# A decoder layer on eight cores: cache tiles as bf16 by casting DMAs, the shifted cache by DRAM copies alone

### What is the reference?

```python
h = rms_norm(x, norm_pre)
z = einsum('btd,de->bte', h, w_in)              # q | k | v | gate_attn | conv a | conv b | gate_conv
att = attend(q, k, v)                           # dilated windows (128,1), (512,4), (2048,16)
c = silu(layer_norm(depthwise_conv(a * sigmoid(b))))
c = einsum('btc,ce->bte', c, conv_pw_w) + conv_pw_b
mix = concatenate([att * silu(g_att), c * silu(g_conv)])
y = einsum('bte,ed->btd', mix, w_out)
out = x + rms_norm(y, norm_post)
# sampled sequences, buf = cache_kv (32, 2048, 2, 12, 128), float32
k_all = concatenate([buf[:, :, 0], k]);  v_all = concatenate([buf[:, :, 1], v])
new_kv_sample = concatenate([buf, kvs], axis=1)[:, 4:]    # the cache moved up by 4 rows
```

### What was edited?

The slots hold bf16, half the bytes each: 18 at first, 26 with those added late. A tile is loaded by a DMA that casts, issued by GpSimd instead of SyncE. TensorE reads the slots directly; the two casting steps and their buffers are gone, and a slot comes free when the value product has read it. Nothing is stored from the slots. The DRAM to DRAM copies cover all 2044 rows of each sequence, 48 rows (576 KB) at a time, 43 per sequence, 172 in all, and are contiguous; the pace of the copies is set anew.

```diff
-    kv32 = [tile(f"kv32_{i}", 512, at=a).rearrange("p (x c) -> p x c", x=2) for i, a in enumerate(slot_at)]
-    k16 = tile("k16", 1024, BF16, at=95744)...
-    v16 = tile("v16", 1024, BF16, at=97792)...
+    slot_at = [89600 + 1024 * i for i in range(10)] + ...          # 26 slots
+    kv16 = [tile(f"kv16_{i}", 512, BF16, at=a).rearrange("p (x c) -> p x c", x=2) for i, a in enumerate(slot_at)]
-    bg = [(b, g) for b in range(4) for g in range(0, 96, 4)]
+    bg = [(b, r0) for b in range(4) for r0 in range(0, 2044, 48)]
-            copy_rate(14000)
+            copy_rate(8000)       # from the ninth tile of x on
-    copy_rate(22500)
+    copy_rate(10700)              # the six head pairs
-    copy_rate(11800)
+    copy_rate(7400)               # gate of the conv group
-    M += [ln(0), lambda: copy_rate(12000), ...
+    M += [ln(0), lambda: copy_rate(10000), ...    # last conv taps, output
-    slots_of = [[0, 1, 2, 3, 4, 5, 6]] * 4 + [[0, 1, 2, 5, 6], [0, 1, 2, 7, 8, 9, 10]]
+    slots_of = [[*range(18)]] * 4 + [[*range(10), *range(14, 18)], [*range(10), *range(18, 26)]]
+            i = min(slots_of[p], key=lambda i: slot_used[i])       # the slot unused for longest
     def value(b, u):
...
-                v16_free = (s.pe,)
+                for t in s.tiles:
+                    slot_free2[t.i] = (s.pe,)
+                    del busy[t.i]
+                load_tiles()
-        def stores(b, u): ...
-        def casts(b, u): ...
-                out += [first, trans(b, u), score(b, u)]
+                out += [trans(b, u), score(b, u)] if last is None else [last, trans(b, u), score(b, u)]
     def blocks(d, at, shift):
-        b, g = at
-        return bass.AP(d.tensor, (b * 2048 + 16 * g + shift) * 3072, [[1152, 32], [16 * 3072, 4], [1, 1152]])
+        b, r0 = at
+        n = 1152 if r0 + 48 <= 2044 else 24 * (2044 - r0)
+        return bass.AP(d.tensor, (b * 2048 + r0 + shift) * 3072, [[n, 128], [1, n]])
     # SyncE: "dload" (kv32 <- ckv) and "dstore" (kvs <- kv32) are gone
     # TensorE, "dtrans"
-      e.wait_ge(s.cast)
-      for k in range(s.n):
+      for k, t in enumerate(s.tiles):
+          e.wait_ge(t.load)
           for x in range(2):
-              ins = h.transpose(..., k16[:, k, 128 * x:128 * x + 128], identb)
+              ins = h.transpose(..., kv16[t.i][:, 0, 128 * x:128 * x + 128], identb)
     # ScalarE and VectorE: "dcast" is gone
     # GpSimd
+            elif s.kind == "dload":
+                e.wait_all(s.need)
+                if t.ct > 2:
+                    h.dma_start(out=kv16[t.i], in_=src).then_inc(t.load[0], 16)
+                else:
+                    for x in range(2):
+                        h.dma_start(out=kv16[t.i][:, x, :], in_=strided(ckv_d, t, x, 0, 0, 32)).then_inc(t.load[0], 16)
```

More of the change, by code:

```diff
@@ L232, in build @@
     o_mx = o_mix - R0
-    slot_at = [89600, 91648, 93696, o_mx + 16640, o_mx + 18688, o_mx + 20800, o_mx + 22848] + [o_hc + 16384 + 2048 * i for i in range(4)]
-    kv32 = [tile(f"kv32_{i}", 512, at=a).rearrange("p (x c) -> p x c", x=2) for i, a in enumerate(slot_at)]
-    k16 = tile("k16", 1024, BF16, at=95744).rearrange("p (k c) -> p k c", k=4)
-    v16 = tile("v16", 1024, BF16, at=97792).rearrange("p (k c) -> p k c", k=4)
+    slot_at = [89600 + 1024 * i for i in range(10)] + [o_mx + a + 1024 * i for a in (16640, 18752, 20800, 22912) for i in range(2)] + [o_hc + 16384 + 1024 * i for i in range(8)]
+    kv16 = [tile(f"kv16_{i}", 512, BF16, at=a).rearrange("p (x c) -> p x c", x=2) for i, a in enumerate(slot_at)]
     kts = tile("kts", 1024, BF16, at=99840).rearrange("p (k h t) -> p k h t", k=4, h=2)
@@ L282, in build @@
     d_ts = [G(f"d_ts{i}", 16) for i in range(2)]
-    d_kl = [G(f"d_kl{i}", 16) for i in range(11)]
-    d_ks = [G(f"d_ks{i}", 16) for i in range(11)]
+    d_kl = [G(f"d_kl{i}", 16) for i in range(26)]
     d_wo = [G(f"d_wo{i}", 16) for i in range(2)]
@@ L291, in build @@
         G("pe_" + n) for n in "cp x proj kt ks s nd ccr ut conv ln pw dt ds dv y".split())
-    a_sq, a_sd, a_hT, a_ev, a_st, a_th, a_kt, a_P, a_ad, a_ut, a_cf, a_cq, a_lsd, a_t, a_y4, a_kts, a_pts, a_s4, a_v16 = (
-        G("a_" + n) for n in "sq sd hT ev st th kt P ad ut cf cq lsd t y4 kts pts s4 v16".split())
+    a_sq, a_sd, a_hT, a_ev, a_st, a_th, a_kt, a_P, a_ad, a_ut, a_cf, a_cq, a_lsd, a_t, a_y4, a_kts, a_pts, a_s4 = (
+        G("a_" + n) for n in "sq sd hT ev st th kt P ad ut cf cq lsd t y4 kts pts s4".split())
     v_cp, v_rs, v_hb, v_hT, v_hth, v_cast, v_g, v_kt, v_s, v_an, v_rec, v_mix = (
@@ L297, in build @@
         G("v_" + n) for n in "u uf up D s1 q1 mean m2 var rstd xa xn ca cmix".split())
-    v_ts, v_k16, v_sps, v_acc, v_fin, v_yo, v_red, v_y = (G("v_" + n) for n in "ts k16 sps acc fin yo red y".split())
+    v_ts, v_sps, v_acc, v_fin, v_yo, v_red, v_y = (G("v_" + n) for n in "ts sps acc fin yo red y".split())
     p_set, p_rs4 = (G("p_" + n) for n in "set rs4".split())
@@ L625, in row_free @@
     def row_free(hd):
-        return sum((slot_free2[i] for i in {8: (3, 4), 9: (3, 4), 10: (5, 6), 11: (5, 6)}.get(hd, ())), ())
+        return sum((slot_free2[i] for i in {8: (10, 11, 12, 13), 9: (10, 11, 12, 13), 10: (14, 15, 16, 17), 11: (14, 15, 16, 17)}.get(hd, ())), ())
     def attention(p):
@@ L724, in build @@
     kq_free[2] = x_end
-    slot_free2.update({i: x_end for i in range(7)})
+    slot_free2.update({i: x_end for i in range(18)})
     hth = add("hth", ev=x_ev[16])
@@ L737, in build @@
     later = []
-    slots_of = [[0, 1, 2, 3, 4, 5, 6]] * 4 + [[0, 1, 2, 5, 6], [0, 1, 2, 7, 8, 9, 10]]
+    slots_of = [[*range(18)]] * 4 + [[*range(10), *range(14, 18)], [*range(10), *range(18, 26)]]
+    slot_used = [0] * 18 + [10000] * 8
     ORDER = (3, 4, 5, 6, 0, 1, 2)
@@ L742, in build @@
         for n, (b, ct) in enumerate((b, ct) for b in range(4) for ct in ORDER):
-            CTL.append(Step("tile", p=p, b=b, ct=ct, i=slots_of[p][n % len(slots_of[p])]))
+            i = min(slots_of[p], key=lambda i: slot_used[i])
+            slot_used[i] = 100 * p + n + 1 if p < 5 else 20000 + n
+            CTL.append(Step("tile", p=p, b=b, ct=ct, i=i))
     busy = {}
@@ L756, in load_tiles @@
             asked[0] += 1
-    k16_free = v16_free = kts_free = sps_free = ()
+    kts_free = sps_free = ()
     acc_free = ()
@@ L778, in cache_steps @@
         hold["ts"] = BI[p]
[L780 to L797, removed]
         def trans(b, u):
             def f():
-                nonlocal k16_free
                 bb, _ = pj.next()
-                s = add("dtrans", n=len(hold["tiles", b, u]), b=bb, cast=hold["cast", b, u].k[-1], free=kts_free)
+                s = add("dtrans", tiles=hold["tiles", b, u], b=bb, free=kts_free)
                 s.pe = pe_dt.next()
@@ L806, in f @@
                 s.need = bank(bb, s.out)
-                k16_free = (s.pe,)
                 hold["kts", b, u] = s.out
-                load_tiles()
             return f
@@ L834, in f @@
             def f():
-                nonlocal v16_free, acc_free
+                nonlocal acc_free
                 bb, _ = pj.next()
                 sc = hold["s", b, u]
-                s = add("dvalue", p=p, b=b, u=u, bank=bb, s=sc, cast=hold["cast", b, u].v[-1], ksn=D[2 * p].ks, free=acc_free)
+                s = add("dvalue", p=p, b=b, u=u, bank=bb, s=sc, tiles=hold["tiles", b, u], ksn=D[2 * p].ks, free=acc_free)
                 s.pe = pe_dv.next()
@@ L986, in build @@
             hTc_free = (pe_proj.now(), v_hth.now())
-            slot_free2.update({i: hTc_free for i in range(7, 11)})
+            slot_free2.update({i: hTc_free for i in range(18, 26)})
             load_tiles()
@@ L1036, in build @@
     weave(F, (rest, 0, 0.5), (later, 0, 1))
-    cache_end = (v_k16.now(), a_v16.now(), pe_dt.now(), pe_ds.now(), pe_dv.now(), v_acc.now(), v_sps.now(), a_kts.now(), a_pts.now(), v_fin.now(), *(g.now() for g in d_ks))
+    cache_end = (pe_dt.now(), pe_ds.now(), pe_dv.now(), v_acc.now(), v_sps.now(), a_kts.now(), a_pts.now(), v_fin.now())
     mix_end = (v_mix.now(), v_an.now(), a_ad.now(), v_rec.now())
@@ L1205, in build @@
     M += [taps[cc](2) for cc in range(4)]
-    M += [ln(0), lambda: copy_rate(12000), taps[0](1), taps[1](1), taps[2](1), taps[3](1)]
+    M += [ln(0), lambda: copy_rate(10000), taps[0](1), taps[1](1), taps[2](1), taps[3](1)]
     M += [gp_load, out_begin]
@@ L1220, in build @@
     assert not bg, len(bg)
-    outs = [d_kvs, *d_ks, d_cc, d_convl, d_convs, *d_st, *d_yo]
+    outs = [d_kvs, d_cc, d_convl, d_convs, *d_st, *d_yo]
     def blocks(d, at, shift):
-        b, g = at
-        return bass.AP(d.tensor, (b * 2048 + 16 * g + shift) * 3072, [[1152, 32], [16 * 3072, 4], [1, 1152]])
+        b, r0 = at
+        n = 1152 if r0 + 48 <= 2044 else 24 * (2044 - r0)
+        return bass.AP(d.tensor, (b * 2048 + r0 + shift) * 3072, [[n, 128], [1, n]])
     def strided(d, t, x, shift, g0, g1):
@@ L1253, in sync_program @@
```

(22 more changed lines are left out.)

### Where does the old version spend its time?

The page is one execution under the profiler, slowest core; times in us unless marked ns, Lnnn a source line. Parts: engine busy times, 40 slices in busy tenths (PEclk is TensorE's granted clock), DMA queues, the critical chain, the costliest instruction groups (busy, mean ns, idle before and its releaser), DMA issues.

```text
span 1170.3 us, 24271 instructions; the slowest of 8 cores (1134.4 to 1170.3 us)
## 1 busy us (share of the span) xinstructions
PE 1026.7 (88%) x8712; PEld 667.1 (57%) x8712; DVE 495.6 (42%) x908; ACT 419.9 (36%) x840; POOL 201.6 (17%) x353
## 2 busy tenths in 40 slices
PE   4698978969979899989997979979987899999996
PEld 2476546656557667676676747766553544444442
DVE  3345223534344343534353424534243546574333
ACT  4356324423434234433443234423331312443111
POOL 2004310024001420043002500133010111111110
PEclk9799998989989999999998989989997999999999
DMA  9769996999878998899989988999998859469998
GB/s 234 180 207 248 222 201 190 223 244 226 212 193 202 292 224 237 223 264 227 218 230 232 245 198 246 227 223 240 217 183 212 205 130 167 119 182 221 241 232 214
DMA packets 148378, 252.44 MB, mean 216 GB/s; under 512 B 17283, under 2 KB 117475, under 8 KB 144116
## 3 DMA queue, kind: packets, MB, share of 16 engines
q0 software_dynamic: 32080, 108.07, 45.6%
q1 hardware_dynamic: 102469, 128.79, 39.6%
q10 hardware_dynamic: 13712, 14.04, 4.0%
HBM read 214.92 MB, written 122.07 MB: 288 GB/s over the span
## 4 chain that ended last, share of the span: by engine, by line
DMA 41%; PE 32%; SPq 14%; DVE 5%; issue 4%; ACT 2%; ACTq 0%; DVEq 0%; POOL 0%; POOLq 0%
DMA kvs<-kv 28%; PE bank L1319 14%; PE bank L1316 7%; SPq L1274 6%; DMA xr<-xo 4%; DMA kv<-ckv 4%; PE bank L1448 4%; SPq L1263 3%; DMA wbf<-win 2%; PE bank L1511 2%; SPq L1260 2%; DMA y<-yo 2%; SPq L1270 2%; SPq L1251 1%; PE bank L1410 1%
## 5 line engine op out<-in xcount | busy, mean ns | idle before, releaser
L1319 PE MATMUL bank<-hTo,wbf 128*128 128x512 bf16 (+1 forms) x1728 | 289.6, 318 | 3.7 <-DVE sg L1675 3.0
L1319 PEld LDWEIGHTS bank<-hTo,wbf 128*128 128x128 bf16 x1728 | 129.3, 99 | 136.2 <-issue 22.7
L1316 PE MATMUL bank<-wbf,hTo 128*128 128x256 bf16 x1536 | 187.2, 283 | 10.2 <-DMA wbf<-win 9.0
L1316 PEld LDWEIGHTS bank<-wbf,hTo 128*128 128x128 bf16 x1536 | 154.2, 102 | 34.6 <-issue 11.6
L1928 POOL DMA_DIRECT2D kvs<-ckv x96 | 53.7, 560 | 574.8 <-PE bank L1319 259.2
L1776 DVE SCALAR_TENSOR_TENSOR bank<-bank,Tt 128x512 f32<-128x512 f32 (+2 forms) x132 | 84.7, 648 | 86.6 <-PE bank L1340 43.5
L1617 ACT ACTIVATE Pt<-bank 128x512 bf16<-128x512 f32 (+2 forms) x132 | 73.8, 559 | 99.2 <-DVE bank L1776 96.1
L1650 ACT ACTIVATE v<-kv 128x256 bf16<-128x256 f32 x168 | 61.0, 413 | 93.9 <-DMA kv<-ckv 88.2
L1316 PE MATMUL bank<-wbf,hTc 128*128 128x256 bf16 x768 | 93.4, 283 | 0.0
L1319 PE MATMUL bank<-hTc,wbf 128*128 128x512 bf16 x384 | 87.9, 383 | 1.4 <-DVE hTc L1745 1.1
L1476 PE MATMUL bank<-identb,k 128*128 128x128 bf16 x336 | 30.1, 236 | 61.2 <-DVE k L1847 61.1
(11 more groups left out here) (165 smaller groups left out, 1291.6 us busy)
## 6 DMA issues: line engine op xcount, KB each, us to landing
kvs<-ckv POOLq DMA_DIRECT2D x96, 576.0 KB, 9.7
wbf<-win POOLq DMA_DIRECT2D x60, 512.0 KB, 10.9
kv<-ckv SPq DMA_DIRECT2D x96, 256.0 KB, 8.1
kvs<-kv SPq DMA_DIRECT2D x96, 256.0 KB, 8.9
kv<-ckv SPq DMA_DIRECT2D x144, 128.0 KB, 6.6
kvo<-st ACTq DMA_DIRECT2D x48, 256.0 KB, 6.8
kvs<-kv SPq DMA_DIRECT2D x96, 128.0 KB, 6.4
V<-Vn POOLq DMA_DIRECT2D x168, 64.0 KB, 7.2
```

The costliest lines, as they stand in the source:

```text
L1316: ins = h.matmul(bk(s.b)[0:n, dst:dst + 256], src[:, k, t0:t0 + n], wbf[w.j][:, k, :], start=(k == 0), stop=(k == 15), skip_group_check=many)
L1319: ins = h.matmul(bk(s.b)[:, dst:dst + n], wbf[w.j][:, k, coff:coff + 128], src[:, k, t0:t0 + n], start=(k == 0), stop=(k == 15), skip_grou ...
```

### How fast was the old version?

| what | before |
|---|---|
| time, median of 3 (lowest to highest) | 1181.26 us (1177.36 to 1184.69) |
| profiled execution: its time, its span (core 5) | 1171.91 us, 1170.3 us |
| spans of the 8 cores in it | 1134.4 to 1170.3 us |
| PE / DVE / ACT / POOL busy | 1026.7 / 495.6 / 419.9 / 201.6 us |
| DMA engines busy, 100 to 300, 300 to 500, 500 to 700, 700 to 900 us | 0.95, 0.91, 0.95, 0.94 |
| DMA engines busy, 900 to 1000, 1000 to 1100, 1100 to 1170 us | 0.80, 0.75, 0.94 |
| moved by the DMA queues | 252.44 MB; software queue 108.07 MB, SyncE's queue 128.79 MB |
| HBM read, written | 214.92 MB, 122.07 MB; 288 GB/s over the span |
| casts of the tiles | V on ACT 168, 61.0 us; K on DVE 168, 41.9 us |
| SyncE waiting for the stores kvs<-kv | 278.6 us in 76 waits |
| chain that ended last | DMA 41% (kvs<-kv 28%), PE 32%, SyncE's queue 14% |

### What was expected?

The prediction took TensorE and the DMA engines both to be near their limit in the six head pairs. 1181 us, less 65 of TensorE's waits, plus 35 for fuller DMA engines and later weights, gave about 1151 us, range 1115 to 1195.

### Faster or slower?

Slower: a run takes 5.3% more time than it did.

The changed kernel took 1242.22 us (median of 4, 1240.17 to 1244.98) against 1179.31 us for the kernel before, measured beside it: 1.0532 times as long, 95% interval 1.0481 to 1.0584. That is some 63 us slower. Now and then one die runs at a lower granted clock and takes some per cent longer; every ratio in this document leaves such executions out, while the medians in us are over all.

A forecast was written before the change was run, and what follows sets the result against it.

The forecast's parts named there:

- TensorE and the DMA engines both near their limit: In the six head pairs: TensorE busy 1026.7 of 1170.3 us, DMA engines 0.91 to 0.95 from 100 to 900 us.
- About 65 us of TensorE's waits go: Tile path in the head pairs: nearly all of 61 us for K's cast and half of 18 us for scores go.
- DMA time, net 350 engine-us, 22 us: DMA engines: 44 MB more copied DRAM to DRAM adds 2950 engine-us, stores removed save 2600; 22 us over 16 engines.
- 35 us off for fuller engines and later weights: Middle of the kernel, already 0.94 busy: much of TensorE's gain can't be cashed, so 35 us is added back.
- The way to the other side, 1205 us by dearer tile packets and late weights in one queue: Software queue: 1 KB tile packets cost half as much again, 80 us, weights late; about 1205 us; slower by over 1%: 0.18.

### Why was the prediction wrong?

The main cause of the slowdown is that some 44 MB of the new cache, which had been stored from SBUF, now go from DRAM to DRAM, on DMA engines that were already nearly full. Putting such copies in the place of the stores, at the changed kernel's pace, with float32 loads and both casts kept, gave 1.0558 times the kernel before: all of the loss, and no part of it from the casting loads. And leaving 43 MB of the copying out took the changed kernel from 1.0387 to 0.9251, 133 us, with everything else in place (both times with the copies asked for in an order that gives packets of 4608 bytes).

The chain from the kernel before to the changed one, in ratios: stores replaced by copies in packets of 4608 bytes 1.0558; then casting loads into 18 slots 1.0387; then packets of 36864 bytes 1.0532. How much of the first step is the bytes and how much the places of the copies, no run separates; places alone, with the same bytes, made it worse by 3.4 points in one trial (1.0387 to 1.0728; a point is 1% of the kernel before).

**TensorE and the DMA engines both near their limit.** The prediction began with this, it was right, and it should have weighed more: the DMA engines were 0.91 to 0.95 busy, and where the copies replaced the stores their packets' time rose by 62 us over 16 engines and the span by 52 us.

**About 65 us of TensorE's waits go.** The step that failed first. The prediction put 79 us of waits (for K's cast, 61.1 us, and for the sampled scores and their copy) down to tiles that came late, held the stores in SyncE's queue to be why they did, and took 65 us off. With the stores replaced by copies and the loads as before, the wait for K's cast was 63.6 us against 61.1: a tile's landing went from 8.1 to 21.9 us, and SyncE, which had stood 278.6 us behind stores, stood 299.3 us behind casts that free a slot. In the changed kernel the wait for the cast has gone, and waits for the sampled scores (40.7 us, before 14.1), weights (44.4 us, before 9.0), prompt rows (35.3 us, before 15.8) and the last stage (27.6 us, before 2.9) took its place: TensorE idles 213 us against 144. The scores were in part not on the tiles' path at all: ScalarE, which makes them, waited 108.3 us for stores of the new K and V, before 8.1. The relief is real only with room on the engines: with 43 MB not copied the three waits of the tile path came to 15 us, 64 us less than before, and the kernel took 1084.6 us.

**DMA time, net 350 engine-us, 22 us.** The term that was mis-sized: 2950 engine-us for the added copies less 2600 for the stores, where an engine-us is one microsecond of one of the 16 DMA engines. The copies were well priced: 2997 measured where they replaced the stores in packets of 4608 bytes. The other parts were not. The packets of the tiles' loads and stores fell by 2220 engine-us and not 2600. The price of 59 a MB had been read off all that went through SyncE's queue; the tiles' own packets took 57 (4970 for 87.9 MB). Loads and stores together had taken 57.9 ns a packet; the loads that were left took 63.9 ns, so either the stores had been cheaper than the mean at which they were priced, or the loads grew dearer; no view parts them. The packets of 4096 bytes (weights and the moves of V), whose bytes did not change, took 314 engine-us more, 411 ns each instead of 386. The sum of all packets rose by 994 engine-us there, 62 us over 16 engines, and the profiled span by 52 us (1170.3 to 1221.8). In the changed kernel the sum rose by 2926, but it can't all be work that the time pays for: with short packets and casting loads the sum is 1014 higher than with short packets and float32 loads, and that kernel is still 1.7 points faster.

**35 us off for fuller engines and later weights.** Far too little, and it was set against a gain that did not come. The price of copies is steep in the middle of the kernel: with 29 copies (17 MB) moved from its two ends into head pairs two to six, the stretch between a fifth of the projections and the last took 811 us instead of 728.

**The way to the other side, 1205 us by dearer tile packets and late weights in one queue.** The sign and the late weights were named, the cause was not. A tile's packet did rise from 58 to 77 ns (19 ns, where this way had taken 30), and weights landed after 26.7 us instead of 10.9; but the casting loads as a whole gained 1.7 points (0.9 between the two kernels with long packets, where the intervals overlap), and with the copies issued by SyncE, in another queue than the weights, the weights still landed after 23.4 us and the kernel was slower (1.0693 against 1.0387).

**What the prediction did not see.** The contiguous pattern of the new copies turned into packets of 36864 bytes. With the same bytes in packets of 4608 the ratio was 1.0387 instead of 1.0532, each to the kernel before timed beside it: 1.45 points, some 17 us, are the form's.

What stays open: whether a copy from DRAM to DRAM costs more than a store because HBM reads it too, or because of the engines' own work. The engine time grew by about 68 engine-us per MB for the added copies (2997 for 43.8 MB) and fell by 51 per MB for the stores (2220 for as much, if the loads beside them had kept their price). HBM moved 288 GB/s before and at most 317 in these runs, as means over the span. The Trainium skill's "HBM Reference", section "Specifications (TRN2)", puts a core's share at about 358 GB/s with both cores of a pair at work. No run here shows whether that bounds this kernel. A run with as many bytes but fewer HBM reads was not tried, nor one with more of the copies at the two ends.

### What carries over to other kernels?

When the DMA engines are over 0.9 busy, as here, price a change in engine time first, class by class of packet, and count a wait as saved only if what it waits for lands sooner: a queue that stands behind stores may hide engines that would deliver no earlier. Data that already lie in SBUF are a cheap source for a write; copying them again from DRAM is a second transfer. Here the casting loads gained 1.7 points and the copies cost 5.6, and the one came with the other: a slot in bf16 can't give back the float32 rows that the new cache needs.

### What did the runs show of the hardware?

A contiguous DRAM to DRAM copy of 589824 bytes became 16 packets of 36864 bytes, and the same region in an order of 32 x 4 runs packets of 4608 bytes. The long ones took 75.2 ns per 1000 bytes against 70.2 for the short ones in the same kernel (66.5 and 65.6 where the tiles are loaded as float32), and the kernel took 1.45 points longer. The page "DMA: Bandwidth & Descriptors" of the Trainium skill, under "Rules for kernel authors", calls 16 large or 128 small descriptors for the same bytes, in a load from flat DRAM into SBUF, a "knob to A/B in profiling, not a rule". Here, from DRAM to DRAM, it came out for the small ones with casting loads, and within the noise with float32 loads (1.0558 and 1.0624).

The shares of the DMA engines went over 1 (1.04 to 1.05) while the bytes per second fell: from 222 to 231 GB/s at 0.91 to 0.95 in the kernel before to 184 to 187 at 1.04 and 1.05. A packet's recorded time grew with what stood beside it, from 292 to 342 ns for the same 4608 bytes in the kernel before and with the copies moved, so a sum of packet times foretells a saving only roughly: short packets took 497 engine-us off the copies and 917 off all packets, 31 and 57 us over 16 engines, and the time fell by 17 us.
